# The taps of a depthwise convolution, divided between VectorE and GpSimd or all on VectorE

**Profile.** One profiled execution on the slowest core, in us unless ns is written; L12 is line 12 of the kernel. 1 busy time (PEld: TensorE's weight loads), 2 busy tenths in 40 slices (PEclk: granted clock), 3 DMA queues, 4 the chain that ended last, 5 costly groups with the idle time before them and its releaser, 6 DMA issues.

```text
span 2020.9 us, 22905 instructions
## 1 busy us (share of the span) xinstructions
PE 1874.7 (93%) x8579; PEld 1512.7 (75%) x8579; DVE 1473.4 (73%) x1128; ACT 1193.3 (59%) x1072; POOL 143.8 (7%) x177
## 2 busy tenths in 40 slices
PE   6999988789998898878799999999999999999996
PEld 4877676668887676656688888888888888888885
DVE  4776767554546855555588888988889888888885
ACT  5546556344435354443476777767777677776773
POOL 2340010200002500100000000000000000000000
PEclk9999999889999999979699999999999999999998
DMA  9556666435554464435199999999999999999993
GB/s 314 179 173 208 232 237 208 136 128 185 178 176 140 154 210 156 136 117 172 46 348 342 358 364 349 349 342 357 361 352 346 342 360 361 345 355 342 359 358 142
DMA packets 227624, 521.31 MB, mean 258 GB/s; under 512 B 8820, under 2 KB 15368, under 8 KB 227568
## 3 DMA queue, kind: packets, MB, share of 16 engines
q1 hardware_dynamic: 224640, 513.70, 73.0%
q0 software_dynamic: 2672, 6.72, 1.3%
q10 hardware_dynamic: 256, 0.13, 0.0%
HBM read 518.26 MB, written 2.26 MB: 258 GB/s over the span
## 4 chain that ended last, share of the span: by engine, by line
PE 79%; DVE 12%; ACT 4%; issue 2%; POOL 1%; DMA 1%; SPq 0%; DVEq 0%; ACTq 0%; POOLq 0%
PE B L1653 17%; PE B L1655 17%; PE B L1654 17%; PE X L1653 5%; PE X L1655 5%; PE X L1654 5%; DVE lo L1083 4%; DVE conv L1240 2%; PE B L2045 2%; ACT hi L671 2%; PE B L1723 2%; PE B L1724 1%; PE X L1695 1%; PE X L2088 1%; DVE yacc L1587 1%
## 5 line engine op out<-in xcount | busy, mean ns | idle before, releaser
L1083 DVE TENSOR_TENSOR lo<-raw,hi 128x2048 fp32r<-128x2048 f32 x491 | 1112.2, 2283 | 263.6 <-ACT hi L671 261.3
L671 ACT CAST hi<-raw 128x2048 fp32r<-128x2048 f32 x491 | 932.7, 1904 | 509.8 <-PE B L1655 382.7
L1653 PE MATMUL B<-hi,xg_hi 128*128 128x512 f32 x896 | 358.7, 400 | 7.4 <-DVE lo L1083 6.6
L1655 PE MATMUL B<-hi,xg_lo 128*128 128x512 f32 x896 | 350.2, 391 | 0.0
L1654 PE MATMUL B<-lo,xg_hi 128*128 128x512 f32 x896 | 350.1, 391 | 0.0
L1653 PE MATMUL B<-hi,hT_hi 128*128 128x512 f32 (+2 forms) x704 | 277.0, 393 | 16.3 <-DVE lo L1083 12.8
L1654 PE MATMUL B<-lo,hT_hi 128*128 128x512 f32 (+2 forms) x704 | 271.0, 385 | 0.0
L1655 PE MATMUL B<-hi,hT_lo 128*128 128x512 f32 (+2 forms) x704 | 270.6, 384 | 0.0
L1653 PEld LDWEIGHTS B<-hi,xg_hi 128*128 128x128 f32 x896 | 168.6, 188 | 54.9 <-DVE lo L1083 22.4
L1655 PEld LDWEIGHTS B<-hi,xg_lo 128*128 128x128 f32 x896 | 168.6, 188 | 36.1
L1654 PEld LDWEIGHTS B<-lo,xg_hi 128*128 128x128 f32 x896 | 168.9, 189 | 32.6
(11 more groups left out here) (319 smaller groups left out, 1742.8 us busy)
## 6 DMA issues: line engine op xcount, KB each, us to landing
raw<-in_moe_w SPq DMA_DIRECT2D x336, 1024.0 KB, 5.2
raw<-in_ada_w SPq DMA_DIRECT2D x48, 1024.0 KB, 5.2
raw<-in_w_in SPq DMA_DIRECT2D x48, 1024.0 KB, 5.1
raw<-in_ffn_w SPq DMA_DIRECT2D x33, 1024.0 KB, 5.1
raw<-in_w_out SPq DMA_DIRECT2D x8, 1024.0 KB, 5.0
raw<-in_a_w_o SPq DMA_DIRECT2D x4, 1024.0 KB, 5.0
raw<-in_w_in SPq DMA_DIRECT2D x4, 832.0 KB, 4.7
raw<-in_w_in SPq DMA_DIRECT2D x4, 512.0 KB, 6.9
```

What stands on the lines that cost most here:

```text
L671: act.copy(hi[:, h, 0:n], raw[:, s, 0:n]).then_inc(S["hi_ready"], 1)
L1083: dve.tensor_tensor(lo[:, s, 0:n], raw[:, s, 0:n], hi[:, h, 0:n].bitcast(F32), ALU.subtract).then_inc(S["lo_ready"], 1)
L1653: pe.matmul(out, s_hi, w_hi, start=start, stop=False)
L1655: return pe.matmul(out, s_lo, w_hi, start=False, stop=stop)
```

**Timings so far.**

- time, median of 3 runs: 2023.84 us (2023.51 to 2024.33)
- time of the profiled execution: 2022.77 us
- its span: 2020.9 us
- TensorE (PE) busy: 1874.7 us, 93%
- VectorE (DVE) busy: 1473.4 us, 73%
- ScalarE (ACT) busy: 1193.3 us, 59%
- GpSimd (POOL) busy: 143.8 us, 7%
- weight tiles split by VectorE, L1083: 491, mean 2283 ns
- the convolution's taps on VectorE, L1240: 88, from 471 to 973 ns
- convolution in layer 0 / layer 1: about 80 to 122 us / 647 to 691 us

**Task.**

```
glu = c_in[..., :C_CH] * jax.nn.sigmoid(c_in[..., C_CH:])
conv = lax.conv_general_dilated(
    glu, lp['c_dw'][:, None, :], window_strides=(1,),
    padding=[(C_CONV_WIDTH // 2, C_CONV_WIDTH // 2)],
    dimension_numbers=('NWC', 'WIO', 'NWC'), feature_group_count=C_CH) + lp['c_dw_b']
out_c = jax.nn.silu(layer_norm(conv, lp['c_ln_g'], lp['c_ln_b'])) @ lp['c_w_o']
```

**Change tried.** The constant `POOL_TAPS`, the tiles `conv_p` and `tap`, GpSimd's loop and the semaphore `c_taps` go. VectorE's loop runs over all taps from 1 to 30, with its split places at k = 2, 6, ... 30 (eight, where k = 2, 6, ... 22 gave six), and the merge becomes a bare semaphore increment behind the same wait on VectorE's own order.

```diff
-POOL_TAPS = 8
...
-        conv_p = place("conv_p", [P, 2, G, P], at=q_at + 4 * 2 * G * (2 * P + 2 * PAD))
-        tap = place("tap", [P, G, P], at=q_at + 4 * 2 * G * (3 * P + 2 * PAD))
...
-                pool.wait_ge(S["c_T_sb"], 2 * (l + 1))
-                for c in range(2):
-                    for k in range(TAPS - POOL_TAPS, TAPS):
-                        w = colp[:, l, 20 + 2 * k + c:21 + 2 * k + c]
-                        if k == TAPS - POOL_TAPS:
-                            chain(pool.tensor_scalar(conv_p[:, c, :, :], glu_p[:, c, :, k:k + P], w, None, ALU.mult))
-                            continue
-                        chain(pool.tensor_scalar(tap[:], glu_p[:, c, :, k:k + P], w, None, ALU.mult))
-                        ins = pool.tensor_tensor(conv_p[:, c, :, :], conv_p[:, c, :, :], tap[:], ALU.add)
-                        if c and k == TAPS - 1:
-                            ins.then_inc(S["c_taps"], 1)
-                        else:
-                            chain(ins)
                 pool.wait_ge(S["c_mv"], l + 1)
...
-                for k in range(1, TAPS - POOL_TAPS):
+                for k in range(1, TAPS):
                     for c in range(2):
                         w = colp[:, l, 20 + 2 * k + c:21 + 2 * k + c]
                         chain(dve.scalar_tensor_tensor(conv[:, c, :, :], glu_p[:, c, :, k:k + P], w, conv[:, c, :, :],
...
                         run(tiles[:1])
                         tiles = tiles[1:]
 
-                dve.wait_ge(S["c_taps"], l + 1)
                 dve.wait_ge(S["dve_order"], order[0])
-                dve.tensor_tensor(conv[:], conv[:], conv_p[:], ALU.add).then_inc(S["c_conv"], 1)
+                dve.sem_inc(S["c_conv"], 1)
                 run(tiles)
```

More of the change, by code:

```diff
@@ L405, in trunk_kernel @@
             "b_exp b_rinv b_pT b_pT_sb b_o b_o_sb b_oT "
-            "c_th c_glu c_T c_T_sb c_taps c_conv c_back c_mv c_rstd c_z c_zth c_act c_zT glu_zero "
+            "c_th c_glu c_T c_T_sb c_conv c_back c_mv c_rstd c_z c_zth c_act c_zT glu_zero "
             "d_pd d_pd_sb d_hd d_hd_sb "
```

**Estimate beforehand.** The prediction took VectorE, slowed by GpSimd, to set the pace where the change acts, with TensorE's waits limiting layer 0. Gains of 2.8 + 3.7 = 6.5 us gave 2017.3 us, 8 times in 10 between 2013.0 and 2020.5.

**Effect.** New time over old: 0.9971, so close to no change.

| | before | with the change |
|---|---|---|
| time, median | 2023.62 us (8 runs, 2022.32 to 2024.33) | 2017.47 us (8 runs, 2015.58 to 2020.06) |
| ratio | | 0.9971, 95% interval 0.9961 to 0.9980 |
| the profiled execution: time, span | 2022.77, 2020.9 us | 2020.06, 2018.3 us |
| VectorE busy | 1473.4 us | 1465.1 us |
| GpSimd busy | 143.8 us | 74.0 us |

The kernel is faster by 6 us. VectorE executes 32 more tap operations and is busy for 8 us less. The timeline of the changed kernel, 676 to 692 us, has the stretch that answers to the earlier trace rows: start and duration in us, engine, line, operation, tiles, count. Lines have moved; taps are L1224 now, splits L1067.

A forecast was written before the change was run, and what follows sets the result against it.

The forecast's parts named there:

- The price of a tap operation: Layer 1 trace before the change: eight tap operations go at 0.60 us each beside GpSimd, 0.40 us once GpSimd has ended.
- VectorE gains 7.7 us: Both layers' convolution: faster taps, shorter splits and the dropped merge save VectorE some 4.0 us in layer 0, 3.7 in layer 1.
- 2.4 us from the taps: Layer 0 convolution: 44 tap operations at 0.60 us, 26.4 us, become 60 at 0.40 us, 24 us.
- 1.65 from the splits: Both layers: about three splits a layer get 0.55 us shorter without GpSimd, 3.3 us together.
- 0.6 from the merge: End of each layer's convolution: the merge of conv_p goes, saving VectorE 0.6 us a layer.
- no more than TensorE's wait of 2.8 us can be won: Layer 0: TensorE has its own tiles and waits only 2.8 us for VectorE's splits, which caps the gain.
- two more splits stand before it: VectorE's loop: two more split places make the convolution end later; in layer 0 this may cost what faster taps give.
- VectorE's gain comes through whole: Layer 1: TensorE waits 4.5 us for splits and 3.4 us for the layer norm, so all 3.7 us should count.
- The strongest way to the other side: Taps' slow pace is VectorE's own chain: 32 more operations add 19 us, near 2040 us; slower by over 0.2%: 0.06.
- The sum of 6.5 us: Whole kernel: 2.8 us from layer 0 plus 3.7 us from layer 1 are won.

**Why the prediction was right.**

The main cause: GpSimd's taps, which read the on-chip memory at the same time as VectorE's two-input operations, slow them from 0.40 to 0.60 us each, and half of the splits of the step from 2.28 to 2.83 us. Without GpSimd's eight taps VectorE does 60 operations a layer in less time (60 x 0.40 = 24 us) than it took for 44 (44 x 0.60 = 26 us). With VectorE's 31 taps left as they are and GpSimd's eight put back beside them (their result unused) the kernel took 2038.0 us instead of 2017.5; with memsets in their place, which read nothing, 2016.7 us.

The Trainium skill says so in "SBUF — State Buffer", section "Who interferes with whom": a VectorE instruction with two inputs in that memory contends with a GpSimd instruction that reads it, not with one that only writes. The traces agree on both halves: 0.60 us an operation beside GpSimd's taps, 0.40 us beside its memsets. That the reads do it, and not GpSimd's arithmetic, rests on the page, since no run has arithmetic without reads. The slowing is not confined to two inputs here: VectorE's two operations of the first tap, with one tile of data as input, took 1.09 us together in layer 0 beside GpSimd's taps and 0.86 us without them.

Point by point:

- **The price of a tap operation, 0.60 us beside GpSimd and 0.40 us alone, taken from two neighbouring stretches of one trace.** It held: 0.40 us throughout the changed kernel (3.17 us for eight), and the splits at 2.3 us. What looked like a risk, that one fast stretch of eight operations carried the whole sum, did no harm: in the kernel with GpSimd's taps beside all 31 the pace changed again in the middle of the loop, when GpSimd ended.
- **VectorE gains 7.7 us, 4.0 us in layer 0 and 3.7 us in layer 1.** The sum of its terms is right, the division is not what they give: 2.4 us from the taps, 1.65 from the splits and 0.6 from the merge are 4.65 us in layer 0, and 0.8 in place of the 2.4 makes 3.05 us in layer 1. With 3.05 us the forecast would have been 2018.0 us. (The merge's 0.6 us stands in no row that was named for it; the trace has it, from 689.99 to 690.59 us.) Both gains came out lower than forecast. From the first tap to the first instruction behind the convolution's step (L1254, now L1237), layer 0 went from 46.8 to 44.0 us and layer 1 from 45.8 to 43.1 us: 2.8 us each. The step that failed is that VectorE's saved work is saved time: the faster engine meets a new wait, for ScalarE's rounded tile, 1.6 us in layer 0 where there was no such wait, and 2.8 us instead of 1.9 in layer 1. Without it the gains would be 4.4 and 3.6 us. ScalarE is late with it because it first waits, 3.4 us in layer 0 and 1.3 us in layer 1, for a result of branch D from TensorE (L1808).
- **Layer 0: no more than TensorE's wait of 2.8 us can be won.** The mechanism was right, the size too low: from VectorE's first tap to its first scaling of branch B behind the layer norm 3.4 us came. The waits are idle time between a matmul's end and the next one's start; by their starts the two cost more. The matmuls on both sides start 2.04 and 1.54 us apart, where others start 0.23 us apart, which is 3.1 us, and the first ones behind a wait are a little slower:

```profile
113.17 0.39 PE L1655 MATMUL B<-hi,hT_lo 128*128 128x512 f32 x1
115.21 0.50 PE L1653 MATMUL B<-hi,hT_hi 128*128 128x512 f32 x1 [1.65 <-DVE lo L1083]
...
120.56 0.39 PE L1655 MATMUL B<-hi,hT_lo 128*128 128x512 f32 x1
122.10 0.47 PE L1653 MATMUL B<-hi,hT_hi 128*128 128x512 f32 x1 [1.15 <-DVE lo L1083]
```

  That TensorE is the bound there is shown by the kernel in which eight taps were left out: VectorE had 6.3 us less to do, and the stage lasted the same 61.20 us. In the changed kernel TensorE did not wait for the signal in layer 0, so it cost nothing there that two more splits stand before it. In layer 1, of which the prediction said nothing in this respect, one more split (2.2 us, from 685.48 to 687.68 us) stands before the signal: this came only 0.8 us earlier after the first tap (42.9 against 43.7 us), and TensorE stood still for 4.8 us until it. The signal ahead of that split was not tried.
- **Layer 1: VectorE's gain comes through whole, 3.7 us.** The number came out (3.8 us), the way to it only in part. VectorE began the layer norm's statistics (L1259, now L1242) 2.3 us earlier after its first tap, 44.2 against 46.5 us; 0.3 us of this were lost again up to the norm's transposes on TensorE. The other 1.7 us were won behind these. Before, TensorE waited 3.4 us for the norm, and its granted clock fell right behind this: the eight matmuls from 701.71 us on started 0.42 us apart instead of 0.23, which is 1.6 us. Now it waits before the norm, runs its slow matmuls while VectorE computes the norm, and is at full clock when the norm is ready. The windows of 4 us below are the kernel before's and then the changed one's; the columns are the stretch, its length, the busy time and count of PE, PEld, DVE, ACT, POOL, then PEclk, the granted clock as a share of 2.4 GHz, and the DMA's share and GB/s. Between them stand the first of the eight slow matmuls and the first one behind them:

```profile
696.00:700.00 4.00, 0.86 (x4) 0.38 (x2) 2.84 (x5) 1.12 (x2) 0.36 (x1) 1.00 0.50 133
700.00:704.00 4.00, 3.71 (x14) 3.05 (x15) 2.90 (x3) 4.00 (x4) 0.00 (x0) 0.72 0.34 132
704.00:708.00 4.00, 4.00 (x17) 3.20 (x16) 1.83 (x1) 0.07 (x1) 0.00 (x0) 0.86 0.00 0
```

```profile
701.71 0.60 PE L1654 MATMUL B<-lo,hT_hi 128*128 128x512 f32 x1
...
705.10 0.42 PE L1653 MATMUL B<-hi,hT_hi 128*128 128x512 f32 x1
```

```profile
688.00:692.00 4.00, 0.94 (x5) 0.95 (x6) 3.72 (x10) 0.00 (x0) 0.00 (x0) 0.64 0.64 241
692.00:696.00 4.00, 4.00 (x11) 3.14 (x11) 1.92 (x6) 0.00 (x0) 1.46 (x4) 0.51 0.02 4
696.00:700.00 4.00, 4.00 (x22) 3.31 (x21) 2.17 (x4) 2.42 (x3) 0.00 (x0) 1.00 0.00 0
700.00:704.00 4.00, 4.00 (x19) 3.31 (x18) 3.96 (x2) 2.77 (x4) 0.00 (x0) 1.00 0.82 261
```

  The norm's transposes start at 700.29 us before, right behind VectorE's last step of the norm (699.54 to 700.23 us); they start at 699.30 us now, and TensorE does not wait ahead of them. From the transposes to the scaling of branch B it took 13.3 us before and takes 11.6 us now. That the clock accounts for this is read from the two traces and was not tried by itself. So the near hit in layer 1 was partly luck: VectorE gave 2.0 us of it, and the clock, which the prediction did not reckon with, the rest.
- **The strongest way to the other side, that the slow pace is VectorE's own (2040 us).** The pace is not its own: it changes in the middle of the loop when GpSimd ends. A time of 2038 us was measured all the same, but for another reason: in that kernel GpSimd's eight taps go on beside VectorE's 31.
- **The sum of 6.5 us.** The two stages gave 7.2 us in the traces (3.4 for the 2.8, 3.8 for the 3.7) and the medians 6.15 us; the changed kernel's executions differ from each other by more than that difference, as the last section shows.

**What to carry to other kernels.**

Work given to GpSimd is not free where VectorE runs operations with two inputs beside it: here VectorE was busy for 1452.6 us when the eight taps were left out, for 1465.1 us when it did them itself, and for 1473.4 us when GpSimd did them (the merge included, 1.4 us). Doing them cost it 12.5 us, having them done 20.8 us. Before dividing such work, look for a stretch of the trace in which the other engine has just ended, and price the same instruction on both sides of that moment. Then ask which engine's wait ends the stage: the same gain on VectorE met TensorE's own limit in one layer, and left a wait of 4.8 us in the other.

**What the runs showed of the hardware.**

The profiled executions differ in when TensorE's granted clock rises at the start. The windows of 10 us of the kernel before, and then of the changed one, columns as above, both long before the first tap:

```profile
30.00:40.00 10.00, 10.00 (x44) 7.17 (x43) 7.12 (x4) 4.44 (x4) 5.99 (x11) 0.86 0.97 194
40.00:50.00 10.00, 8.79 (x50) 6.55 (x48) 4.31 (x3) 5.53 (x6) 0.00 (x0) 1.00 1.04 340
```

```profile
30.00:40.00 10.00, 10.00 (x25) 6.23 (x23) 4.88 (x3) 3.98 (x3) 5.66 (x11) 0.50 0.98 233
40.00:50.00 10.00, 10.00 (x49) 8.10 (x50) 4.58 (x2) 2.93 (x4) 0.00 (x0) 0.80 0.70 222
```

At 1.2 GHz (0.50) TensorE did 25 instructions where it did 44 with the clock mostly at 2.4 GHz, on the same program up to there, and 4.7 us were lost by the first tap; all of the lag is there when VectorE starts its scaling of `modcol` (L1110, now L1094), at 51.92 us before and 56.85 us in the changed kernel. The executions of the three other kernels lie between, with 0.61 to 0.63 in 30 to 40 us and the first tap at 81.7 to 82.0 us. That the clock is the cause is read from this order and was not tried. Marks inside the trace leave this out; whole times do not: the changed kernel's eight runs lie between 2015.58 and 2020.06 us.

GpSimd stalls as well: in the kernel before, its multiply of 128x256 took 0.98 us, and 2.84 us where VectorE's split of 128x2048 ran (675.08 to 677.92 us, the split from 674.31 to 677.13 us). VectorE's tap operations beside GpSimd did not all slow down alike: most took about 0.47, 0.70 or 0.95 us each, and 0.60 us is their mean pace by starts.
